# Second layer's gate and up projections: plain float32 matmuls on the raw weights in place of paired float32r ones

## The edit

`whole_fp32` takes the place of `paired`. Where it is true (the second layer), the gate and up products are one float32 matmul for each block: raw weights from `stage`, the float32 tokens `scaled_x` (now all 8 chunks kept) as 130 moving columns, and the result whole in PSUM. The hi and lo parts of the gate and up weights, of the tokens, the copy of the low half and the join are gone; the taps read PSUM. TensorE waits for the loads themselves, and the load of chunk k now waits for the gate or up product of chunk k-3. Down is as it was. The first layer is as it was, but for two tiles in place of one for its token parts.

```diff
-    paired = 2 * n <= GROUP
+    whole_fp32 = 2 * n <= GROUP
+    SPLIT = ("down",) if whole_fp32 else KINDS
...
-        xn = ph.sbuf("xn", [P, DC, 2, n], F32R)
-        xn_hi, xn_lo = xn[:, :, 0, :], xn[:, :, 1, :]
-        scaled_x = ph.sbuf("scaled_x", [P, 4, n])
+        if whole_fp32:
+            xn_hi = xn_lo = None
+            scaled_x = ph.sbuf("scaled_x", [P, DC, n])
+        else:
+            xn_hi, xn_lo = ph.sbuf("xn_hi", [P, DC, n], F32R), ph.sbuf("xn_lo", [P, DC, n], F32R)
+            scaled_x = ph.sbuf("scaled_x", [P, 4, n])
...
-            return whole[kind][:, k % 2, :] if paired else pre[kind][k % 2][:, 0:n]
+            return pre[kind][k % 2][:, 0:n]
...
-                        sp.wait_ge(lo_done[kind], k - RAW + 1)
+                        sp.wait_ge(lo_done[kind] if kind in SPLIT else product[kind], k - RAW + 1)
                         weights.load(sp, kind, k)
...
                 def up_product(kind, k):
-                    pe.wait_ge(lo_done[kind], k + 1)
+                    if whole_fp32:
+                        pe.wait_ge(loaded[kind][k % RAW], 16 * (k // RAW + 1))
+                    else:
+                        pe.wait_ge(lo_done[kind], k + 1)
                     if k >= 2:
-                        pe.wait_ge(joined[kind] if paired else conv[kind], k - 1)
+                        pe.wait_ge(conv[kind], k - 1)
...
-                            pe.wait_ge(xn_lo_done, c + 1)
-                        w_hi, w_lo = (parts[kind][:, k % RING[kind], c * P:(c + 1) * P] for parts in (hi, lo))
-                        if paired:
-                            ins = paired_matmuls(pe, pre[kind][k % 2][:, 0:2 * n], w_hi, w_lo,
-                                                 xn[:, c].rearrange("p a s -> p (a s)"), c == 0, c == DC - 1)
+                            pe.wait_ge(scaled if whole_fp32 else xn_lo_done, c + 1)
+                        if whole_fp32:
+                            ins = pe.matmul(values(kind, k), raw[kind][:, k % RAW, c * P:(c + 1) * P], scaled_x[:, c],
+                                            start=c == 0, stop=c == DC - 1)
                         else:
+                            w_hi, w_lo = (parts[kind][:, k % RING[kind], c * P:(c + 1) * P] for parts in (hi, lo))
                             ins = split_matmuls(pe, pre[kind][k % 2][:, 0:n], w_hi, w_lo, xn_hi[:, c], xn_lo[:, c],
                                                 c == 0, c == DC - 1)
...
                 def split_hi(kind, k):
-                    if k >= FC:
+                    if k >= FC or kind not in SPLIT:
                         return
...
                 def last_tap(kind, k):
-                    act_.wait_ge(joined[kind] if paired else product[kind], k + 1)
+                    act_.wait_ge(product[kind], k + 1)
...
                     if k < FC:
-                        join("gate", k)
                         split_lo("gate", k + 2)
-                        join("up", k)
```

More of the change, by code:

```diff
@@ L1930, in conv_ffn @@
         diagonals, rstd = ph.sbuf("diagonals", [P, len(groups), P]), pre["up"][1]
-        xn = ph.sbuf("xn", [P, DC, 2, n], F32R)
-        xn_hi, xn_lo = xn[:, :, 0, :], xn[:, :, 1, :]
-        scaled_x = ph.sbuf("scaled_x", [P, 4, n])
+        if whole_fp32:
[4 more added lines that the diff above has]
+            scaled_x = ph.sbuf("scaled_x", [P, 4, n])
         raw, loaded = weights.raw, weights.loaded
-        hi = {kind: ph.sbuf(f"{kind}_hi", [P, RING[kind], D], F32R) for kind in KINDS}
-        lo = {kind: ph.sbuf(f"{kind}_lo", [P, RING[kind], D], F32R) for kind in KINDS}
+        hi = {kind: ph.sbuf(f"{kind}_hi", [P, RING[kind], D], F32R) for kind in SPLIT}
+        lo = {kind: ph.sbuf(f"{kind}_lo", [P, RING[kind], D], F32R) for kind in SPLIT}
         acc = {kind: ph.sbuf(f"{kind}_acc", [P, 2, m]) for kind in ("gate", "up")}
@@ L1943, in conv_ffn @@
         act_hi, act_lo = hidden_parts[:, :, 0, :], hidden_parts[:, :, 1, :]
-        low_half = {kind: ph.sbuf(f"{kind}_low_half", [P, 2, n]) for kind in ("gate", "up")} if paired else None
-        whole = {kind: ph.sbuf(f"{kind}_whole", [P, 2, n]) for kind in ("gate", "up")} if paired else None
-        low_copied = {kind: ph.sem(f"{kind}_low_copied") for kind in ("gate", "up")}
-        joined = {kind: ph.sem(f"{kind}_joined") for kind in ("gate", "up")}
         hi_done = {kind: ph.sem(f"{kind}_hi_done") for kind in KINDS}
@@ L2063, in last_tap @@
                                     bias=column(kind, None, k), scale=column(kind, TAPS - 1, k)).then_inc(tap2[kind], 1)
-                def copy_low(kind, k):
-                    act_.wait_ge(product[kind], k + 1)
-                    if k >= 2:
-                        act_.wait_ge(joined[kind], k - 1)
-                    act_.activation(low_half[kind][:, k % 2, :], pre[kind][k % 2][:, n:2 * n], ACT.Copy)\
-                        .then_inc(low_copied[kind], 1)
                 def gate(k):
@@ L2086, in _ @@
                 act_.activation(table_loader[:, :], core.ones[:, 0:1], ACT.Silu)
-                for c in range(DC):
+                for c in range(0 if whole_fp32 else DC):
                     act_.wait_ge(scaled, c + 1)
@@ L2099, in _ @@
                     if k < FC:
-                        if paired:
-                            copy_low("gate", k)
-                        else:
-                            last_tap("gate", k)
+                        last_tap("gate", k)
                         split_hi("gate", k + 2)
-                        if paired:
-                            copy_low("up", k)
                     if k and k not in GATED_FIRST:
@@ L2141, in split_lo @@
                        .then_inc(lo_done[kind], 1)
-                def join(kind, k):
-                    if not paired:
-                        return
-                    dve.wait_ge(low_copied[kind], k + 1)
-                    if k >= 2:
-                        dve.wait_ge(conv[kind], k - 1)
-                    dve.tensor_tensor(values(kind, k), pre[kind][k % 2][:, 0:n], low_half[kind][:, k % 2, :], ALU.add)\
-                       .then_inc(joined[kind], 1)
                 def middle_tap(kind, k):
@@ L2190, in _ @@
                     if c < DC:
-                        if c >= 4:
+                        if c >= 4 and not whole_fp32:
                             dve.wait_ge(xn_lo_done, c - 3)
                         g = COL_F_NORM + layer * DC + c
-                        dve.scalar_tensor_tensor(scaled_x[:, c % 4], core.xT[:, c, start:start + n], core.cols[:, g:g + 1],
+                        dve.scalar_tensor_tensor(scaled_x[:, c % scaled_x.shape[1]], core.xT[:, c, start:start + n], core.cols[:, g:g + 1],
                                                  rstd[:, 0:n], ALU.mult, ALU.mult).then_inc(scaled, 1)
-                    if c >= 2:
+                    if c >= 2 and not whole_fp32:
                         rest_of_x(c - 2)
```

## The computation

```python
def conv_ffn(x, g, w_up, conv_w, conv_b, w_down):
    h = rms_norm(x, g) @ w_up                      # 1024 -> 2 * 2816
    hp = jnp.pad(h, ((0, 0), (CONV_WIDTH - 1, 0), (0, 0)))
    acc = conv_b
    for j in range(CONV_WIDTH):                    # 3 taps over positions
        acc = acc + conv_w[j] * hp[:, j:j + s]
    gate, up = jnp.split(acc, 2, axis=-1)
    return (jax.nn.silu(gate) * up) @ w_down       # 2816 -> 1024
```

## Where the time went without the edit

| | us |
|---|---|
| median of 3 runs | 957.84 (956.35 to 966.34) |
| profiled execution, slowest core (core 5), its span | 962.2 |
| the same, fastest core (core 0) | 950.0 |
| second layer's FFN on core 5, first gate matmul to the end | 813.4 to 962.2 |

### Profiler output for the unedited kernel

One profiled execution on the slowest core, in us unless ns is written; L12 is line 12 of the kernel. 1 busy time (PEld: TensorE's weight loads), 2 busy tenths in 40 slices (PEclk: granted clock), 3 DMA queues, 4 the chain that ended last, 5 costly groups with the idle time before them and its releaser, 6 DMA issues. The chain is left out here.

```text
span 962.2 us, 14564 instructions; the slowest of 8 cores (950.0 to 962.2 us)
## 1 busy us (share of the span) xinstructions
PE 794.8 (83%) x5014; PEld 701.4 (73%) x5014; DVE 729.3 (76%) x1421; ACT 470.9 (49%) x921; POOL 310.5 (32%) x288
## 2 busy tenths in 40 slices
PE   4859967667786886899959999999796965999997
PEld 4859844442464555798949999999775965988986
DVE  4998697879999999532477667666577557999997
ACT  4765446551232222564346555554362642777773
POOL 0544471760000003910251232222278145134432
PEclk9979968987757765899969999999977766788887
DMA  8414302000000000200808544551060234877760
GB/s 237 157 45 106 106 0 71 1 1 0 1 1 0 1 0 1 88 1 1 277 30 283 185 168 176 197 198 56 5 190 9 81 137 170 265 251 238 253 220 22
DMA packets 36343, 101.68 MB, mean 106 GB/s; under 512 B 4656, under 2 KB 14384, under 8 KB 35504
## 3 DMA queue, kind: packets, MB, share of 16 engines
q1 hardware_dynamic: 36272, 100.77, 31.7%
HBM read 100.21 MB, written 0.52 MB: 105 GB/s over the span
## 5 line engine op out<-in xcount | busy, mean ns | idle before, releaser
L2129 POOL TENSOR_TENSOR ffn_down_lo<-stage,ffn_down_hi 128x1024 fp32r<-128x1024 f32 x44 | 108.5, 2467 | 220.3 <-ACT ffn_down_hi L2056 219.8
L2140 DVE TENSOR_TENSOR ffn_gate_lo<-stage,ffn_gate_hi 128x1024 fp32r<-128x1024 f32 x44 | 54.4, 1236 | 53.2 <-ACT ffn_gate_hi L2056 53.2
L650 ACT ACTIVATE latent_att_p<-latent_att_p,latent_att_low 128x896 f32<-128x896 f32 (+2 forms) x17 | 18.5, 1085 | 117.9 <-DVE latent_att_low L641 117.9
L598 PE MATMUL latent_att_scores<-latent_kT,latent_qT 96*128 96x512 f32 (+1 forms) x64 | 48.9, 910 | 31.4 <-DVE latent_att_low L641 31.4
L153 PE MATMUL ffn_gate_psum<-ffn_xn,ffn_gate_hi 128*128 128x258 f32 x176 | 51.6, 293 | 3.9 <-DVE ffn_xn L2166 3.8
L808 DVE TENSOR_SCALAR_CACHE_REDUCE topk_above<-latent_att_rest,latent_att_low_limit 16x768 bf16<-16x768 uint16 (+2 forms) x48 | 52.3, 1130 | 1.7
L2140 DVE TENSOR_TENSOR ffn_up_lo<-stage,ffn_up_hi 128x1024 fp32r<-128x1024 f32 x44 | 53.5, 1216 | 0.0
L911 POOL TENSOR_TENSOR topk_equal<-topk_equal,topk_above 16x768 bf16<-16x768 bf16 (+1 forms) x2 | 4.1, 2070 | 150.3 <-DVE topk_equal L881 150.3
L161 PE MATMUL ffn_gate_psum<-ffn_xn,ffn_gate_hi 128*128 128x260 f32 x176 | 49.6, 312 | 3.4 <-DVE ffn_xn L2166 3.4
L598 PEld LDWEIGHTS latent_att_scores<-latent_kT,latent_qT 96*128 96x128 f32 x64 | 16.1, 278 | 48.3 <-DVE latent_att_low L641 33.6
L154 PE MATMUL ffn_gate_psum<-ffn_xn,ffn_gate_hi 128*128 128x258 f32 x176 | 51.0, 290 | 0.0
(11 more groups left out here) (396 smaller groups left out, 2956.1 us busy)
## 6 DMA issues: line engine op xcount, KB each, us to landing
stage<-in_w_up SPq DMA_DIRECT2D x88, 512.0 KB, 5.7
stage<-in_w_down SPq DMA_DIRECT2D x44, 512.0 KB, 3.6
index_xk<-in_x_keys SPq DMA_DIRECT2D x4, 1024.0 KB, 8.5
global_causal<-in_w_in SPq DMA_DIRECT2D x32, 128.0 KB, 3.1
stage<-in_e_w_out SPq DMA_DIRECT2D x8, 512.0 KB, 6.2
stage<-in_o_w_out SPq DMA_DIRECT2D x8, 512.0 KB, 5.3
stage<-in_o_w_in SPq DMA_DIRECT2D x24, 128.0 KB, 4.8
stage<-in_o_w_in SPq DMA_DIRECT2D x8, 256.0 KB, 8.5
```

Of the source, the lines that this page charges most:

```text
L598: ins = pe.matmul(self.scores[u % self.depth][0:unit.rows, at:at + n], q, k[:, at:at + n], start=i == 0, stop=i == last)
L650: act.activation(p, p, ACT.Exp, bias=self.low[0:unit.rows, row, h:h + 1], scale=-1.0, accum_out=self.sum[0:unit.rows, row, h:h + 1]).then_ ...
L2129: pool.tensor_tensor(lo["down"][:, k % RING["down"]], raw["down"][:, k % RAW], hi["down"][:, k % RING["down"]].bitcast(F32), ALU.subtract) ...
L2140: dve.tensor_tensor(lo[kind][:, r], raw[kind][:, k % RAW], hi[kind][:, r].bitcast(F32), ALU.subtract)\
```

## On the chip

Faster: a run takes 3.3% less time than it did.

The changed kernel takes 928.25 us (median of 4 runs, 924.77 to 949.49), the kernel before 957.68 in the same comparison (4 runs, 956.35 to 966.34). The ratio is 0.9669, with a 95% interval from 0.9633 to 0.9704: 3.3% faster. In the run of 949.49 us cores 4 to 7, one die, had mean clocks of 0.832 to 0.848 against 0.872 to 0.885 on the others, and the ratio leaves it out; the other three runs have a median of 925.80. A second comparison, further down, gave 926.32 against 960.08 us, a ratio of 0.966 [0.963, 0.9691].

A forecast was written before the change was run, and what follows sets the result against it. VectorE was taken to bound second-layer steps, TensorE after the change. Steps 26.0, start 4.5 and end 0.6 sum to 31 us, less 1 us for transfers, off the runs' median of 957.84: 928 us, range 921 to 947.

The forecast's parts named there:

- rival A: The forecast itself: TensorE bounds second-layer steps, last core at full clock, 921 to 934 us; chance 0.48.
- The record and the step: Second-layer gate and up: 112 ns per 130-column float32 record, so a step falls from 6.27 to 4.97 us.
- the profile's row: Float32 records of 64 columns before the change: 111 ns each where streaming needs 53, so the weight load sets the pace.
- The count of steps: Second layer, k = 2 to 21: 20 steps each save 1.30 us, 26.0 us in all.
- The start: Second-layer FFN's start: no wait for token remainders and a shorter first gate product save 4.5 us, bounds 2.5 and 6.
- VectorE, ScalarE, GpSimd: Second-layer steps: all three fall below TensorE's step; VectorE at most 4.6 us, ScalarE 2.6, GpSimd 2.4.
- rival D: Second-layer steps: `hidden`'s remainder misses its 0.7 us of cover; step 5.4 us, time 935; chance 0.06.
- The transfers: Second-layer weight loads: later issue costs nothing while bandwidth holds; 1 us deducted, DMA share about 0.9.
- rival C: Transfers bound second-layer steps: 1.57 MB each, at 5.6 us a step 939 us; chance 0.12.
- rival B: Last core gets clock 0.81 in the second layer's FFN: step 5.86 us, time 944.5; chance 0.25.
- Slower (E): Float32 weight load not hidden under 130 columns: slower from 152 ns a record, 965 us at 166 ns; chance 0.05.

The follow-up runs named there:

- experiment 4: Changed kernel with 66 moving columns in seven of eight blocks of second-layer gate and up products, then with 194 throughout: 932.79 and 964.33 us.
- the version with both repairs: Changed kernel with GpSimd's feed-forward weight copies waiting for the diagonals, and the second layer's down load issued first: 922.66 us, ratio 0.9622 to the kernel before.
- experiment 5: Changed kernel with half of the second layer's gate and up blocks, 920.68 us; separately, without its down loads from chunk 3 on, 924.45 us.
- experiment 1: Kernel before, without VectorE's lo remainders of second-layer gate and up weights from chunk 3 on: 948.42 us, ratio 0.9891.
- experiment 2: Kernel before, with the joined rows written to PSUM so that the second layer's taps read PSUM: 948.94 us, ratio 0.9889.
- experiment 6: Changed kernel with GpSimd's copies waiting for the diagonals, 922.87 us; down load first, 925.27; both, 922.66; unchanged again, 926.32.

## Looking back

### Why the prediction came out right, and where its steps did not

The forecast was 928.0 us, the median 928.25, inside the range, and rival A is what happened. That the two agree to 0.3 us is partly luck, as two terms were off and the median takes in the run of 949.49. The other comparison, 33.8 us between medians, and the stage's 32.3 us say that the gain was 2 to 4 us greater than the 30 forecast. Term by term, 26.0 + 4.5 + 0.6 = 31.1 us were taken and 24.6 + 6.8 + 0.9 = 32.3 measured.

**The record and the step.** Forecast 112 ns and 4.97 us; measured 111 ns (median; 110 to 115) and 4.97. Experiment 4, with the records of 16 weight columns, shows that the reason was the right one. The Trainium skill ("TensorE: Matmul & The Clock Gate", LDWEIGHTS (loading the stationary operand)) has a load take about columns / 1.2 ns, an estimate of 107 ns for 128; the 66-column records at 112 decide for the profile's row.

**The count of steps.** Twenty steps at 1.30 us were counted. Nineteen had it (24.6 us). The twentieth lies in the last stretch, of which the sum expected 1.30 + 0.6 = 1.9 us, and that gave 0.95. With no products after it, chunk 21's own chain seems to decide there, not VectorE's pace; no run separates the two. This term was 1 us too high.

**The start.** 4.5 us were taken, with bounds of 2.5 and 6; measured are 1.8 + 4.7 + 0.3 = 6.8, beyond the upper bound. The wait of 1.6 us went as foreseen. The gate product was costed at half clock, 3.5 us, a gain of 3.0. As a mean over the cores it went from 6.38 to 2.71 us, a gain of 3.7; on core 1 it took 2.11, because the clock rose within it (0.87 in the stretch above). In the kernel before, core 5, TensorE stood at half clock through the whole gate product, 4.63 us busy of 6.45, and idle between for the split of the tokens. For up 0 the sum had no gain, less 0.1 for a lower clock; it went from 2.86 to 1.79 us on average, a gain of 1.1. Step 1 gave 0.3 that the sum left out. So the terms that were mis-sized are the two products of step 0, up 0 the most. That the clock might rise sooner stood only in the bounds, and it does not rise early every time: on core 1 of the version with both repairs the gate product took 3.47 us at 0.50, and in experiment 4 three dense cores stayed at 0.50 for three steps. Step 0 took 3.9 to 5.1 us by core, under the 7 named.

**VectorE, ScalarE, GpSimd.** All below TensorE, as forecast. VectorE is busy 52.59 / 70 x 4.97 = 3.7 us a step, under the 4.6 named as the most. No tap is over 0.35 us (0.35 to 0.48 taken). The remainder of `hidden` has 0.64 us of cover where 0.7 was worked out; this was a thin margin, and rival D did not come about, except behind the one late load.

**The transfers.** One microsecond was deducted; 0.4 to 0.7 us were lost on the cores that had a stall. That rival C got only 0.12 holds by the result, but the margin was thinner than the prediction says: the share was foreseen at 0.9 and measured at 0.99, and experiment 5 puts the transfers' own pace 0 to 0.2 us below TensorE's. The value of 5.6 us a step, from the start of the kernel, was too pessimistic; 322 GB/s from core 0's row was nearly right (329 to 338).

**The clock of the last core (B).** In the profiled run no core had 0.81 between 820 and 915 us; all had 1.00. In the run of 949.49 us the four cores of one die had mean clocks of 0.832 to 0.848; two of them ended at 941.6 and 947.3, near the 944.5 of rival B, the other two at 928.9 and 924.4. In which stage their clock was low is not on record. What decides between the two was not found, and no experiment here could switch it. By the rule of the Trainium skill ("TensorE: Matmul & The Clock Gate", Part 1) all cores would have been at 13/16 in that stretch and a step 5.86 us; the row at 1.00 says that it did not hold there.

**Slower (E)** needed 152 ns a record. By experiment 4 it would take some 180 columns (152 x 2.4 / 2) to get there; at 194 the kernel is in fact slower than before, 964.33 us.

**What the prediction did not say** is what each engine's relief was worth alone, and the expectation for experiment 1 shows that it wasn't understood: taking VectorE's load away was expected to bring TensorE to its own pace at once. Under VectorE stood ScalarE's queue, 0.45 us above TensorE. The change cleared both, so the forecast didn't suffer.

### What to carry to other kernels

Cost a matmul at the longer of its weight load and its stream, and read both prices off rows of the same data type at other column counts; here 128 float32 weight columns cost 111 ns whether 64 or 130 columns follow. When the busiest engine is relieved, walk the chain of the engine below it before naming the next pace. And look for VectorE operations with both inputs in SBUF beside long GpSimd operations: moving one input to PSUM took 9.7 us off the kernel before (experiment 2), and letting the short operation go first took 2.7 us off the stage of the changed one (experiment 6), each at the price of one wait.

### What the hardware showed that had not been expected

- Float32r matmuls of 260 columns lie 120 ns apart, 12 ns above their 260 cycles at 2.4 GHz; float32 records of 130 columns, as many cycles, 111.
- A 128x128 VectorE operation of 0.3 us took 2.2 to 2.5 us in nearly every step behind GpSimd with both inputs in SBUF, and 0.34 us reading PSUM at the same place.
- Eight cores drew 272 to 333 GB/s each for 70 us with TensorE dense at a granted clock of 1.00 on all of them, and up to 338 GB/s at a share of 1.00.
- In experiment 5, with half of the blocks, core 0 had a granted clock of 0.79 in 60 us with TensorE busy 50.58 us, and core 7 of the same run 1.00 with 42.44 us busy. Gaps alone do not decide.
- In experiment 4, at 66 columns, TensorE was busy 22.00 of 22 us on core 5 at a granted clock of 0.50. Being busy without a gap does not decide either.
